# Feed-forward of a hybrid trunk: short down jobs after each of twelve pairs, in place of down segments between runs of pairs

## Chip, cores and metric

One core of one Trainium2 chip. The metric is the device time of one execution, in microseconds; the time before is the median of three runs.

## What is computed

One inference step of a four-layer trunk on 512 latent and 128 context tokens, 640 columns in all, width 1024. Each layer has a token mixer (layer 0 and 3 multi-scale pooling, layer 1 a gated linear recurrence, layer 2 differential attention) and then a gated feed-forward with a 3x3 depthwise convolution; norms are modulated by a conditioning vector. The change is in the feed-forward, which every layer has:

```python
D_FF = ((8 * D_MODEL // 3) + 127) // 128 * 128          # 2816
def conv_ffn(h, rows, cols, w_up, conv_w, conv_b, w_down):
    u = (h @ w_up).reshape(bsz, rows, cols, 2 * D_FF)
    u = depthwise 3x3 convolution of u (zero padding) + conv_b
    a, v = jnp.split(u, 2, axis=-1)
    return (jax.nn.silu(a) * v).reshape(bsz, n, D_FF) @ w_down
x = x + gt2 * conv_ffn(...)
```

## The kernel before

Everything lies transposed: 128 channels on the partitions, the 640 tokens in the free dimension. D_FF has 22 tiles of 128 channels. A **pair** p (0 to 21) is tile p of the `a` half and tile p of the `v` half of the up-projection. All weights go through **jobs**: a job makes one 128x640 result in PSUM. An up job runs over 8 tiles of h, so a pair is two up jobs, index p and 22 + p. A down job runs over some tiles of g (the gated product) for one of the eight output tiles o of x, and its result is added to x. Every float32 product is made of three fp32r products (high x high, high x low, low x high) in two halves of 320 columns: a job over k tiles is 6k matmuls.

The order of the jobs is written in `SEGMENTS` (L45) and turned into a list by `tile_plan`; every engine runs through the same list. Before, a layer's feed-forward is: ten pairs, eight down jobs over g tiles 0 to 7, eight pairs, eight down jobs over tiles 8 to 11, four pairs, eight down jobs over tiles 12 to 17, eight over tiles 18 to 21; 76 jobs. g lies in a ring of ten slots (pair p in slot p % 10).

What each engine does for job n:

- SyncE (SP) issues the transfer of the weights, as soon as the low part of job n - 4 has been made.
- ScalarE (ACT) rounds them (`high`, L815) three jobs ahead, in `ahead`.
- GpSimd (POOL) subtracts for the low part (L405).
- TensorE (PE), in `job`, waits for the low part and at L421 until job n - 4 has been used (`job_used`), since job n writes accumulator slot n % 4 (`SLOTS` is 4); then come the matmuls (L430).
- For an up job ACT copies the result times the centre tap (L1090) and VectorE (DVE) adds the other taps: twenty operations for the two halves of a pair together (L1543), the last of which on each side raises `job_used`. Among the taps of pair p DVE also gates pair p - 1 (L1505, after ACT's SiLU, L1076) and makes the low part of its g (L1509, after ACT's rounding, L1078). For the last pair of a run, ACT's `finish` and DVE's gate and low part follow at once.
- For a down job DVE adds the result to x (`add_x`, L1187).

Modulation **units**: the conditioning's linear map (128 columns a unit) is spread over the feed-forward jobs, one unit ahead of each of the first 56 jobs of layer 0 and the first 48 of layers 1 and 2; layer 3 has none. `ffn_mod` (L480), which PE runs ahead of job n, waits for slot n % 4 as well, multiplies the unit (L459) into a spare part of the slot, and for the unit of job n - 2 runs a pick (L492), once ACT has moved that unit (`move_unit`, L832).

Of the kernel before, what the change touches and what calls it, by code (L numbers as in the profile page):

```python
# [28 lines left out]
KT = D_MODEL // P  # L29
# [15 lines left out]
SEGMENTS = [("up", 0, 10), ("down", 0, 8), ("up", 10, 8), ("down", 8, 4), ("up", 18, 2), ("up", 20, 2),  # L45
            ("down", 12, 6), ("down", 18, 4)]
# [23 lines left out]
def tile_plan():  # L70

    plan = [("mod", 0, c, KT) for c in range(EARLY)]
    for layer, kind in enumerate(KINDS):
        if kind == 1:
            for h in range(HEADS):
                plan += [("hgrn_in", layer, part * HEADS + h, KT) for part in (0, 3, 4, 1, 2)]
            plan += [("hgrn_out", layer, o, KT) for o in range(KT)]
        elif kind == 2:
            for h in range(HEADS):
                plan += [("diff_in", layer, part * HEADS + h, KT) for part in (0, 1, 2)]  # L80
            plan += [("diff_out", layer, o, KT) for o in range(KT)]
        mods = ffn_mods(layer)
        for what, p0, n in SEGMENTS:
            if what == "up":
                jobs = [("up", layer, index, KT) for p in range(p0, p0 + n) for index in (p, NPAIR + p)]
            else:
                jobs = [("down", layer, (p0, n, o), n) for o in range(KT)]
            for job in jobs:
                if mods:
                    plan.append(mods.pop(0))  # L90
                plan.append(job)
        assert not mods
    return plan
# [52 lines left out]
def trunk(nc, dram):  # L146
    ctx = ExitStack()
    with ctx:
# [173 lines left out]
        def x_updates(k):  # L322
# [6 lines left out]
            return job_used, first[("up", layer - 1)] + 2 * NPAIR + KT * (sum(what == "down" for what, *_ in SEGMENTS) - 1)  # L329
# [15 lines left out]
        def segments(layer):  # L345


            n = first["up", layer]
            for what, p0, count in SEGMENTS:
                yield what, p0, count, n  # L350
                n += 2 * count if what == "up" else KT
# [58 lines left out]
        def _(pe):  # L410
# [112 lines left out]
            for layer, kind in enumerate(KINDS):  # L523
# [260 lines left out]
                for what, p0, count, n in segments(layer):  # L784
                    if what == "up":
                        for m in range(n, n + 2 * count):
                            if p0 == 0 and m == n:
                                pe.wait_ge(sqrt_done, 2 * layer + 2)
                            ffn_mod(m)
                            job(m, KT, lambda k: h_hi[:, k, :], lambda k: h_lo[:, k, :],  # L790
                                KT * split_norms[2 * layer + 1] if m == first["up", layer] else None)
                    else:
                        pe.wait_ge(g_ready, g_at + p0 + count)
                        for m in range(n, n + KT):
                            ffn_mod(m)
                            job(m, count, lambda k: g_hi[:, (p0 + k) % RING_G, :], lambda k: g_lo[:, (p0 + k) % RING_G, :])
# [4 lines left out]
        def _(act):  # L801
# [120 lines left out]
            for layer, kind in enumerate(KINDS):  # L922
# [147 lines left out]
                for what, p0, count, n in segments(layer):  # L1070
                    if what == "up":
                        def finish(d, side, slot):

                            if d >= 2:
                                act.wait_ge(g_ready, d - 1)
                            nc.scalar.activation(sil[side][:], acc_a[side][:], ACT.Silu).then_inc(silu_done, 1)  # L1076
                            act.wait_ge(gated, d + 1)
                            nc.scalar.activation(g_hi[:, slot, :], sil[side][:], ACT.Copy).then_inc(g_rounded, 1)  # L1078

                        for p in range(p0, p0 + count):  # L1080
                            done, pair = g_at + p, p % 2
                            for side in range(2):
                                m = n + 2 * (p - p0) + side
                                ahead(m)
                                act.wait_ge(job_done, m + 1)
                                move_unit(m)
                                if done >= 2:
                                    act.wait_ge(gated, done - 1)
                                c10 = p * 20 + side * 10
                                nc.scalar.activation((acc_a, acc_v)[side][pair][:], result[m % SLOTS], ACT.Identity,  # L1090
                                                     bias=conv[:, c10 + 9:c10 + 10],
                                                     scale=conv[:, c10 + 4:c10 + 5]).then_inc(center_done, 1)
                            if p > p0 or p0 == 20:

                                act.wait_ge(job_used, n + 2 * (p - p0) - 1)
                                finish(done - 1, 1 - pair, (p - 1) % RING_G)
                        if p0 != 18:

                            act.wait_ge(job_used, n + 2 * count - 1)
                            finish(g_at + p0 + count - 1, 1, (p0 + count - 1) % RING_G)  # L1100
                    else:
                        for m in range(n, n + KT):
                            ahead(m)
                            if unit_in(m) is not None:
                                act.wait_ge(job_done, m + 1)
                                move_unit(m)
# [7 lines left out]
        def _(dve):  # L1114
# [132 lines left out]
            for layer, kind in enumerate(KINDS):  # L1247
# [251 lines left out]
                for what, p0, count, n in segments(layer):  # L1499
                    if what == "up":  # L1500
                        def gate(d, side, used):

                            dve.wait_ge(job_used, used)
                            dve.wait_ge(silu_done, d + 1)
                            V.tensor_tensor(sil[side][:], sil[side][:], acc_v[side][:], ALU.mult).then_inc(gated, 1)  # L1505

                        def low_g(d, side, slot):
                            dve.wait_ge(g_rounded, d + 1)
                            V.tensor_tensor(g_lo[:, slot, :], sil[side][:], g_hi[:, slot, :].bitcast(F32),  # L1509
                                            ALU.subtract).then_inc(g_ready, 1)  # L1510

                        for p in range(p0, p0 + count):
                            done, pair = g_at + p, p % 2
                            m = n + 2 * (p - p0)
                            views = []
                            for side, dst in enumerate((acc_a[pair], acc_v[pair])):
                                u = result[(m + side) % SLOTS]
                                views.append((u[:, 0:N_SAMPLE].rearrange("p (r c) -> p r c", c=GRID_W),
                                              dst[:, 0:N_SAMPLE].rearrange("p (r c) -> p r c", c=GRID_W),
                                              u[:, N_SAMPLE:T], dst[:, N_SAMPLE:T], p * 20 + side * 10))  # L1520

                            taps = [(dy, dx) for dy in (-1, 0, 1) for dx in (-1, 0, 1) if (dy, dx) != (0, 0)]
                            for step, (dy, dx) in enumerate([("p", -1), ("p", 1)] + taps):
                                if p > p0 or p0 == 20:

                                    if step == 4:
                                        gate(done - 1, 1 - pair, m)
                                    if step == 7:
                                        low_g(done - 1, 1 - pair, (p - 1) % RING_G)
                                for side in range(2):  # L1530
                                    us, ds, up, dp, c10 = views[side]
                                    if step == 0:

                                        dve.wait_ge(center_done, 2 * done + side + 1)
                                        add_unit(m + side)
                                    if dy == "p":
                                        a, b = max(0, -dx), N_PROMPT - max(0, dx)
                                        src, out, w = up[:, a + dx:b + dx], dp[:, a:b], 4 + dx
                                    else:
                                        r0, r1 = max(0, -dy), ROWS - max(0, dy)  # L1540
                                        a, b = max(0, -dx), GRID_W - max(0, dx)
                                        src, out, w = us[:, r0 + dy:r1 + dy, a + dx:b + dx], ds[:, r0:r1, a:b], 4 + 3 * dy + dx
# [133 lines left out]
```

## Time and profile before

| | |
|---|---|
| median of 3 runs | 3514.69 us (3513.03 to 3518.75) |
| profiled execution | 3521.5 us, span 3519.7 us |
| mean granted TensorE clock | 0.954 |
| busy: PE / DVE / ACT / POOL | 92% / 56% / 29% / 24% |
| transfers | 306 MB, mean 87 GB/s |

A busy share is of the whole span. A matmul's row is longer (some 0.31 us) than the spacing at which PE issues them, so idle times of PE are read from one row's end to the next row's start, or from the starts. The granted clock is a share of 2.4 GHz: 1.00, or 0.50 at 1.2 GHz; between these a stretch has some of both.

### The profile page before, as it was taken

How to read it: one execution, taken by the hardware profiler on the slowest of the kernel's cores; microseconds unless marked ns; L12 is line 12 of the kernel's file. 1: busy time of each engine (PE TensorE's matmuls, PEld its weight loads, DVE VectorE, ACT ScalarE, POOL GpSimd, SP SyncE). 2: the span in 40 equal slices, each digit the busy share in tenths (PEclk: the TensorE clock that was granted, in tenths of full speed). 3: DMA queues.
4: the chain of work that ended last, by engine and by line, in shares of the span. 5: the costliest groups of instructions: out<-in, count | busy, mean ns of one | idle time of the engine just before them, and what ended most of it. 6: DMA issues, size and time to landing. Idle time of an engine off the chain costs nothing.

```text
span 3519.7 us, 54731 instructions
## 1 busy us (share of the span) xinstructions
PE 3227.1 (92%) x23328; PEld 3035.8 (86%) x23328; DVE 1974.5 (56%) x3582; ACT 1025.0 (29%) x1553; POOL 845.1 (24%) x388
## 2 busy tenths in 40 slices
PE   6899999898899968999999799988999998899997
PEld 5699989888888857999999688877999897799997
DVE  1386475356666642682854455525747563694863
ACT  2232232221111102332322355523323223332322
POOL 0122223321111102223233111121322331233232
PEclk8899999999999958999999999988999999899999
DMA  8133333211111101333322111112333312122121
GB/s 327 69 132 132 132 114 122 77 56 41 34 47 45 40 5 54 123 132 132 124 92 78 48 46 48 51 42 87 132 132 132 113 53 92 51 73 76 48 83 59
DMA packets 95714, 305.91 MB, mean 87 GB/s; under 512 B 11248, under 2 KB 19696, under 8 KB 94832
## 3 DMA queue, kind: packets, MB, share of 16 engines
q1 hardware_dynamic: 85104, 286.71, 23.0%
q10 hardware_dynamic: 10368, 15.70, 1.3%
q8 instruction: 185, 3.03, 0.3%
q14 instruction: 57, 0.47, 0.0%
HBM read 297.65 MB, written 4.72 MB: 86 GB/s over the span
## 4 chain that ended last, share of the span: by engine, by line
PE 84%; DVE 12%; ACT 2%; issue 1%; DMA 1%; SPq 0%; ACTq 0%; DVEq 0%
PE acc L430 55%; PE acc L447 10%; PE acc L413 3%; PE acc L459 3%; PE acc L502 2%; PE acc L634 2%; PE acc L635 2%; DVE hgrn_qf L1348 2%; PE acc L515 2%; PE acc L703 1%; PE acc L492 1%; DVE ffn_sq L1165 1%; DVE h_lo L1179 1%; DVE ffn_acc_v L1543 1%; DVE ffn_rstd L1153 1%; DVE ffn_acc_a L1543 1%
## 5 line engine op out<-in xcount | busy, mean ns | idle before, releaser
L405 POOL TENSOR_TENSOR w_lo<-w_raw,w_hi 128x1024 fp32r<-128x1024 f32 (+2 forms) x384 | 844.9, 2206 | 2637.4 <-ACT w_hi L815 2637.4
L430 PE MATMUL acc<-h_hi,w_hi 128*128 128x320 f32 x2816 | 891.2, 316 | 48.0 <-DVE h_lo L1179 48.0
L430 PE MATMUL acc<-h_lo,w_hi 128*128 128x320 f32 x2816 | 876.7, 311 | 0.0
L430 PE MATMUL acc<-h_hi,w_lo 128*128 128x320 f32 x2816 | 876.6, 311 | 0.0
L815 ACT ACTIVATE w_hi<-w_raw 128x1024 fp32r<-128x1024 f32 (+2 forms) x384 | 368.5, 964 | 815.9 <-DMA w_raw<-in_wall 393.4
L1543 DVE SCALAR_TENSOR_TENSOR ffn_acc_v<-acc,ffn_conv,ffn_acc_v 128x441 f32<-128x441 f32 (+3 forms) x880 | 541.2, 615 | 99.5 <-ACT ffn_acc_v L1090 99.5
L430 PEld LDWEIGHTS acc<-h_hi,w_hi 128*128 128x128 f32 x2816 | 534.1, 190 | 61.0 <-issue 30.6
L1543 DVE SCALAR_TENSOR_TENSOR ffn_acc_a<-acc,ffn_conv,ffn_acc_a 128x441 f32<-128x441 f32 (+3 forms) x880 | 542.3, 616 | 64.4 <-ACT ffn_acc_a L1090 54.5
L430 PE MATMUL acc<-g_hi,w_hi 128*128 128x320 f32 x1664 | 524.3, 315 | 24.8 <-DVE ffn_acc_a L1543 14.5
L430 PEld LDWEIGHTS acc<-h_lo,w_hi 128*128 128x128 f32 x2816 | 535.1, 190 | 0.0
L430 PEld LDWEIGHTS acc<-h_hi,w_lo 128*128 128x128 f32 x2816 | 534.4, 190 | 0.0
L430 PE MATMUL acc<-g_lo,w_hi 128*128 128x320 f32 x1664 | 519.4, 312 | 0.0
L430 PE MATMUL acc<-g_hi,w_lo 128*128 128x320 f32 x1664 | 519.2, 312 | 0.0
L447 PE MATMUL acc<-h_hi,w_hi 128*128 128x320 f32 x1024 | 335.9, 328 | 31.8 <-DVE h_lo L1179 25.6
L430 PEld LDWEIGHTS acc<-g_hi,w_hi 128*128 128x128 f32 x1664 | 317.7, 191 | 26.5 <-issue 15.7
L1187 DVE SCALAR_TENSOR_TENSOR x<-acc,mod,x 128x512 f32<-128x512 f32 (+1 forms) x288 | 144.3, 544 | 328.4 <-PE acc L430 328.4
L447 PE MATMUL acc<-h_hi,w_lo 128*128 128x320 f32 x1024 | 321.7, 314 | 0.0
L447 PE MATMUL acc<-h_lo,w_hi 128*128 128x320 f32 x1024 | 321.6, 314 | 0.0
L430 PEld LDWEIGHTS acc<-g_lo,w_hi 128*128 128x128 f32 x1664 | 317.5, 191 | 0.0
L430 PEld LDWEIGHTS acc<-g_hi,w_lo 128*128 128x128 f32 x1664 | 317.0, 191 | 0.0
L1128 DVE TENSOR_TENSOR mod<-acc,mod_b 128x2 f32<-128x2 f32 (+1 forms) x162 | 25.3, 156 | 452.4 <-ACT ffn_acc_v L1090 196.5
L447 PEld LDWEIGHTS acc<-h_hi,w_hi 128*128 128x128 f32 x1024 | 198.0, 193 | 39.3 <-issue 25.1
(190 smaller groups left out, 3623.4 us busy)
## 6 DMA issues: line engine op xcount, KB each, us to landing
w_raw<-in_wall SPq DMA_DIRECT2D x288, 512.0 KB, 4.0
mod_late<-in_wall SPq DMA_DIRECT2D x152, 512.0 KB, 3.3
mod_early<-in_wall SPq DMA_DIRECT2D x40, 512.0 KB, 8.0
w_raw<-in_wall SPq DMA_DIRECT2D x64, 256.0 KB, 2.9
w_raw<-in_wall SPq DMA_DIRECT2D x32, 384.0 KB, 3.0
box<-box_in ACTq DMA_DIRECT2D x2, 3008.0 KB, 16.4
x<-in_x SPq DMA_DIRECT2D x1, 2560.0 KB, 21.7
out_y<-pool_h SPq DMA_DIRECT2D x8, 320.0 KB, 3.0
```

Of the source, the lines that this page charges most:

```text
L405: nc.gpsimd.tensor_tensor(w_lo[j][:, 0:used], w_raw[j][:, 0:used], w_hi[j][:, 0:used].bitcast(F32), ALU.subtract).then_inc(lo_done, 1)
L413: mm = nc.tensor.matmul(out, a, b, start=(k == 0), stop=(k == len(terms) - 1), skip_group_check=skip)
L430: mm = nc.tensor.matmul(result[j][:, c0:c1], w, h, start=(k == 0 and u == 0), stop=(k == nk - 1 and u == 2))
L447: mm = nc.tensor.matmul(ps[:, c0:c1], w[j][:, wk], h[:, k, c0:c1], start=(k == 0 and u == 0), stop=(k == KT - 1 and u == 2), skip_group_ch ...
L459: mm = nc.tensor.matmul(out[q:q + 32, :], cond[:, kt, :], raw[:, kt * P:(kt + 1) * P], start=(kt < 4), stop=(kt >= 4), skip_group_check=True)
L502: mm = nc.tensor.matmul(result[0][:, c0:c1], ones_h[:], sq[kt % 2][:, c0:c1], start=(kt == 0), stop=(kt == KT - 1))
L515: mm = nc.tensor.transpose(dst[:, c * P:(c + 1) * P], src[:, c * P:(c + 1) * P], ident[:])
L634: nc.tensor.matmul(halves(acc[s], 1), kf[:, at], halves(qf, 1), start=True, stop=True)
L635: mm = nc.tensor.matmul(halves(acc[s], 0), kb[:, at], halves(qb, 0), start=True, stop=True)
L815: nc.scalar.activation(w_hi[j][:, 0:used], w_raw[j][:, 0:used], ACT.Copy).then_inc(hi_done, 1)
L1187: ins = V.scalar_tensor_tensor(out=x[:, o, c0:c1], in0=src[:, c0:c1], scalar=scalars[:, at + row:at + row + 1], in1=x[:, o, c0:c1], op0=AL ...
L1543: ins = V.scalar_tensor_tensor(out=out, in0=src, scalar=conv[:, c10 + w:c10 + w + 1], in1=out, op0=ALU.mult, op1=ALU.add)
```

## The change

`SEGMENTS` gives way to `FFN_ORDER`. After each of pairs 5 to 16 stand two down jobs over four tiles of g: tiles 0 to 3 after pairs 5 to 8, 4 to 7 after 9 to 12, 8 to 11 after 13 to 16. Then come pairs 17 to 21, eight down jobs over tiles 12 to 19 and eight over tiles 20 and 21. A layer has 84 jobs, with as many matmuls as before. All engines walk this one list. ACT now finishes pair p - 1 after copying pair p, whatever stands between, and the last pair after the second down job behind it; DVE gates a pair and makes its low part in the taps of the next pair, and for the last pair after the second and third down job. On DVE the taps of a pair stand ahead of the two add_x. The slots, `job`, `ffn_mod` and the rule by which units are placed (one ahead of each of the first jobs) stay.

```diff
-SEGMENTS = [("up", 0, 10), ("down", 0, 8), ("up", 10, 8), ("down", 8, 4), ("up", 18, 2), ("up", 20, 2),
-            ("down", 12, 6), ("down", 18, 4)]
+LAST_DOWN = (20, 2)
+def ffn_order():
+    chunks = {p0 + 5: (p0, 4) for p0 in (0, 4, 8)}
+    order, downs = [], []
+    for p in range(NPAIR):
+        order += [("up", p), ("up", NPAIR + p)]
+        if p in chunks:
+            downs += [("down", (*chunks[p], o)) for o in range(KT)]
+        order += downs[:2]
+        downs = downs[2:]
+    return order + [("down", (*chunk, o)) for chunk in ((12, 8), LAST_DOWN) for o in range(KT)]
...
 # PE
+                for n, what, index in ffn_jobs(layer):
+                    ffn_mod(n)
                     if what == "up":
+                        job(n, KT, lambda k: h_hi[:, k, :], lambda k: h_lo[:, k, :],
+                            KT * split_norms[2 * layer + 1] if n == first["up", layer] else None)
                     else:
+                        p0, count, o = index
+                        if o == 0:
+                            pe.wait_ge(g_ready, g_at + p0 + count)
+                        job(n, count, lambda k: g_hi[:, (p0 + k) % RING_G, :], lambda k: g_lo[:, (p0 + k) % RING_G, :])
...
 # ACT
+                for m, what, index in ffn_jobs(layer):
+                    ahead(m)
                     if what == "up":
+                        side, p = divmod(index, NPAIR)
+                        act.wait_ge(job_done, m + 1)
+                        move_unit(m)
...
+                        nc.scalar.activation((acc_a, acc_v)[side][p % 2][:], result[m % SLOTS], ACT.Identity, ...)
+                        if side and p:
+                            finish(p - 1)
                     else:
+                        if unit_in(m) is not None:
+                            act.wait_ge(job_done, m + 1)
+                            move_unit(m)
+                        if m == first["up", layer] + LAST_UP + 2:
+                            finish(NPAIR - 1)
...
 # DVE
+                for m, what, index in ffn_jobs(layer):
                     if what == "up":
+                        if index >= NPAIR:
+                            taps_of(index - NPAIR, m - 1)
                     else:
+                        dve.wait_ge(job_done, m + 1)
...
+                        add_unit(m)
+                        dve.wait_ge(job_used, m)
...
+                        add_x(o, result[m % SLOTS], mod[:, layer % 2, :], 2 * (40 + o)).then_inc(job_used, 1)
+                        if m == first["up", layer] + LAST_UP + 2:
+                            gate_up(NPAIR - 1)
+                        if m == first["up", layer] + LAST_UP + 3:
+                            low_g(NPAIR - 1)
```

## Rows read from the trace of the kernel before

**Rows 1.** The page's part 1: busy us, share of the span, instructions.
```profile
PE 3227.1 (92%) x23328; PEld 3035.8 (86%) x23328; DVE 1974.5 (56%) x3582; ACT 1025.0 (29%) x1553; POOL 845.1 (24%) x388
```

**Rows 2.** By stretch: length, busy PE, PEld, DVE, ACT, POOL (instructions), granted clock, DMA share, GB/s.
```profile
3023.00:3329.00 306.00, 306.00 (x2087) 306.00 (x2087) 221.66 (x389) 94.62 (x112) 109.64 (x44) 1.00 0.21 70
3434.00:3494.70 60.70, 60.07 (x408) 59.84 (x408) 17.66 (x34) 13.17 (x19) 19.51 (x13) 1.00 0.13 42
```

**Rows 3.** The chain that ended last, by time: start us, length us, what.
```profile
492.32 7.15 PE acc L430 x48
500.35 7.16 PE acc L430 x48
...
3020.73 308.12 PE acc L430 x2091
3341.52 80.42 PE acc L430 x528
```

**Rows 4.** Timeline of PE, layer 3, around pair 17: start us, us, idle before.
```profile
3328.67 0.31 PE L430 MATMUL acc<-g_hi,w_hi 128*128 128x320 f32 x1
...
3341.52 0.61 PE L430 MATMUL acc<-g_hi,w_hi 128*128 128x320 f32 x1 [5.65 <-DVE ffn_acc_a L1543]
```

**Rows 5.** The chain through that stretch, its start and end: start us, us.
```profile
3328.87 0.90 ACT ffn_acc_v L1090
...
3340.69 0.69 DVE ffn_acc_a L1543
```

**Rows 6.** Timeline of PE at the same place of layer 0.
```profile
520.33 0.64 PE L459 MATMUL acc<-mod_late,cond 128*32 128x128 f32 x16 [3.80 <-DVE ffn_acc_a L1543]
523.47 0.59 PE L492 MATMUL acc<-pick,mod_s 128*128 128x2 f32 x2 [2.50 <-ACT mod_s L832]
```

**Rows 7.** Busy time by stretch, columns as in rows 2.
```profile
523.50:533.50 10.00, 10.00 (x65) 9.61 (x66) 3.19 (x10) 1.51 (x4) 3.71 (x3) 0.77 0.29 100
623.00:635.00 12.00, 9.87 (x68) 9.63 (x67) 7.41 (x13) 4.53 (x6) 6.28 (x4) 1.00 0.19 56
1252.00:1310.00 58.00, 36.33 (x161) 34.54 (x162) 25.98 (x62) 0.74 (x1) 0.00 (x0) 0.50 0.02 5
1967.90:1971.60 3.70, 0.10 (x1) 0.02 (x1) 0.46 (x3) 1.99 (x4) 0.65 (x1) 1.00 0.45 142
1971.60:1981.60 10.00, 9.97 (x52) 9.17 (x53) 0.22 (x1) 1.96 (x3) 4.04 (x2) 0.83 0.30 107
3341.50:3351.50 10.00, 9.98 (x49) 10.00 (x50) 4.95 (x9) 3.57 (x6) 5.18 (x4) 0.70 0.37 115
3351.50:3426.00 74.50, 74.50 (x510) 74.50 (x509) 44.41 (x82) 21.31 (x25) 27.22 (x12) 1.00 0.24 82
```

**Rows 8.** Timeline of PE, layer 0, third job of the six-tile segment.
```profile
625.59 0.39 PE L430 MATMUL acc<-g_hi,w_hi 128*128 128x320 f32 x1 [2.13 <-DVE ffn_acc_a L1543]
```

**Rows 9.** Timeline of DVE in the stretch of rows 4: start us, us.
```profile
3337.42 0.81 DVE L1509 TENSOR_TENSOR g_lo<-ffn_sil,g_hi 128x640 fp32r<-128x640 f32 x1
```

**Rows 10.** Groups by line and shape, 3023 to 3329 us: busy us, mean ns.
```profile
L405 POOL TENSOR_TENSOR w_lo<-w_raw,w_hi 128x1024 fp32r<-128x1024 f32 x41 | 105.2, 2584 | 273.6 <-ACT w_hi L815 273.6
L815 ACT ACTIVATE w_hi<-w_raw 128x1024 fp32r<-128x1024 f32 x40 | 41.7, 1048 | 33.2 <-PE acc L430 33.2
L1509 DVE TENSOR_TENSOR g_lo<-ffn_sil,g_hi 128x640 fp32r<-128x640 f32 x16 | 18.1, 1134 | 0.8 <-ACT g_hi L1078 0.8
```

**Rows 11.** The same, 3434 to 3496 us, layer 3's last down segments.
```profile
L1187 DVE SCALAR_TENSOR_TENSOR x<-acc,mod,x 128x512 f32<-128x512 f32 x16 | 12.0, 750 | 42.0 <-PE acc L430 42.0
L405 POOL TENSOR_TENSOR w_lo<-w_raw,w_hi 128x512 fp32r<-128x512 f32 x8 | 10.4, 1298 | 24.1 <-ACT w_hi L815 24.1
L1187 DVE SCALAR_TENSOR_TENSOR x<-acc,mod,x 128x128 f32<-128x128 f32 x16 | 5.5, 342 | 0.0
L815 ACT ACTIVATE w_hi<-w_raw 128x512 fp32r<-128x512 f32 x8 | 5.1, 632 | 29.9 <-PE acc L430 29.9
```

**Rows 12.** Transfers: issues by line, KB each, median us to landing.
```profile
w_raw<-in_wall SPq DMA_DIRECT2D x64, 256.0 KB, 2.9
```

More of the change, by code:

```diff
@@ L43 @@
 RING_G = 10
-SEGMENTS = [("up", 0, 10), ("down", 0, 8), ("up", 10, 8), ("down", 8, 4), ("up", 18, 2), ("up", 20, 2),
-            ("down", 12, 6), ("down", 18, 4)]
+LAST_DOWN = (20, 2)
[8 more added lines that the diff above has]
+        downs = downs[2:]
+    assert not downs
+    return order + [("down", (*chunk, o)) for chunk in ((12, 8), LAST_DOWN) for o in range(KT)]
+FFN_ORDER = ffn_order()
 RANGES = [(0, N_SAMPLE, 0), (N_SAMPLE, T, 1)]
@@ L82, in tile_plan @@
         mods = ffn_mods(layer)
[L83 to L91, printed above, removed]
+        for what, index in FFN_ORDER:
+            if mods:
+                plan.append(mods.pop(0))
+            plan.append((what, layer, index, KT if what == "up" else index[1]))
         assert not mods
@@ L328, in x_updates @@
             layer = k // 2
-            return job_used, first[("up", layer - 1)] + 2 * NPAIR + KT * (sum(what == "down" for what, *_ in SEGMENTS) - 1)
+            return job_used, first[("up", layer - 1)] + len(FFN_ORDER) - KT
         def unit_slot(g):
@@ L343, in trunk, with ffn_jobs, up_job @@
         box_in = nc.inline_tensor(box_matrices(), "box_in").ap()
[L345 to L351, printed above, removed]
+        def ffn_jobs(layer):
+            return [(first["up", layer] + i, what, index) for i, (what, index) in enumerate(FFN_ORDER)]
+        LAST_UP = max(i for i, (what, _) in enumerate(FFN_ORDER) if what == "up")
+        def up_job(layer, p):
+            return first["up", layer] + FFN_ORDER.index(("up", p))
         block = ctx.enter_context(nc.Block())
@@ L783, in _ @@
                 g_at = NPAIR * layer
-                for what, p0, count, n in segments(layer):
+                pe.wait_ge(sqrt_done, 2 * layer + 2)
+                for n, what, index in ffn_jobs(layer):
+                    ffn_mod(n)
                     if what == "up":
[L786 to L791, printed above, removed]
-                    else:
[L793 to L796, printed above, removed]
+                        job(n, KT, lambda k: h_hi[:, k, :], lambda k: h_lo[:, k, :],
+                            KT * split_norms[2 * layer + 1] if n == first["up", layer] else None)
+                    else:
+                        p0, count, o = index
+                        if o == 0:
+                            pe.wait_ge(g_ready, g_at + p0 + count)
+                        job(n, count, lambda k: g_hi[:, (p0 + k) % RING_G, :], lambda k: g_lo[:, (p0 + k) % RING_G, :])
             norm(2 * DEPTH, NJOBS)
@@ L1069, in _ @@
                 g_at = NPAIR * layer
-                for what, p0, count, n in segments(layer):
-                    if what == "up":
[L1072 to L1100, printed above, removed]
-                    else:
[L1102 to L1106, printed above, removed]
@@ new lines, in finish @@
+                def finish(p):
+                    d, pair = g_at + p, p % 2
+                    act.wait_ge(job_used, up_job(layer, NPAIR + p) + 1)
+                    if d >= 2:
+                        act.wait_ge(g_ready, d - 1)
+                    nc.scalar.activation(sil[pair][:], acc_a[pair][:], ACT.Silu).then_inc(silu_done, 1)
+                    act.wait_ge(gated, d + 1)
+                    nc.scalar.activation(g_hi[:, p % RING_G, :], sil[pair][:], ACT.Copy).then_inc(g_rounded, 1)
@@ new lines, in _ @@
+                for m, what, index in ffn_jobs(layer):
+                    ahead(m)
+                    if what == "up":
+                        side, p = divmod(index, NPAIR)
+                        done = g_at + p
+                        act.wait_ge(job_done, m + 1)
+                        move_unit(m)
+                        if done >= 2:
+                            act.wait_ge(gated, done - 1)
+                        c10 = p * 20 + side * 10
+                        nc.scalar.activation((acc_a, acc_v)[side][p % 2][:], result[m % SLOTS], ACT.Identity,
+                                             bias=conv[:, c10 + 9:c10 + 10],
+                                             scale=conv[:, c10 + 4:c10 + 5]).then_inc(center_done, 1)
+                        if side and p:
+                            finish(p - 1)
+                    else:
+                        if unit_in(m) is not None:
[3 more added lines that the diff above has]
+                            finish(NPAIR - 1)
@@ L1498, in _ @@
                 g_at = NPAIR * layer
-                for what, p0, count, n in segments(layer):
-                    if what == "up":
[L1501 to L1542, printed above, removed]
-                                    ins = V.scalar_tensor_tensor(out=out, in0=src, scalar=conv[:, c10 + w:c10 + w + 1],
-                                                                 in1=out, op0=ALU.mult, op1=ALU.add)
-                                    if step == 9:
-                                        ins.then_inc(job_used, 1)
-                                    else:
-                                        ins.then_inc(dve_step, 1)
-                                        steps[0] = steps[0] + 1
-                                    if step < 9 and not (step == 0 and side == 0):
-                                        dve.wait_ge(dve_step, steps[0] - 1)
-                                    if step == 8 and side == 1:
-                                        dve.wait_ge(dve_step, steps[0])
-                        if p0 != 18:
-                            last = g_at + p0 + count - 1
-                            gate(last, 1, n + 2 * count)
-                            low_g(last, 1, (p0 + count - 1) % RING_G)
-                    else:
-                        dve.wait_ge(job_used, n)
-                        dve.wait_ge(mod_ready, mods_ready(layer, CHUNKS_MOD))
-                        for o in range(KT):
-                            m = n + o
-                            dve.wait_ge(job_done, m + 1)
-                            if unit_in(m) is not None:
-                                dve.wait_ge(mod_moved, EARLY // BATCH + unit_in(m) - EARLY + 1)
-                            add_unit(m)
-                            add_x(o, result[m % SLOTS], mod[:, layer % 2, :], 2 * (40 + o)).then_inc(job_used, 1)
@@ new lines, in gate_up, with low_g @@
+                def gate_up(p):
+                    pair = p % 2
+                    dve.wait_ge(job_used, up_job(layer, NPAIR + p) + 1)
+                    dve.wait_ge(silu_done, g_at + p + 1)
+                    V.tensor_tensor(sil[pair][:], sil[pair][:], acc_v[pair][:], ALU.mult).then_inc(gated, 1)
+                def low_g(p):
+                    dve.wait_ge(g_rounded, g_at + p + 1)
+                    V.tensor_tensor(g_lo[:, p % RING_G, :], sil[p % 2][:], g_hi[:, p % RING_G, :].bitcast(F32),
+                                    ALU.subtract).then_inc(g_ready, 1)
@@ new lines, in taps_of @@
+                def taps_of(p, m):
+                    done, pair = g_at + p, p % 2
+                    views = []
+                    for side, dst in enumerate((acc_a[pair], acc_v[pair])):
+                        u = result[(m + side) % SLOTS]
+                        views.append((u[:, 0:N_SAMPLE].rearrange("p (r c) -> p r c", c=GRID_W),
+                                      dst[:, 0:N_SAMPLE].rearrange("p (r c) -> p r c", c=GRID_W),
+                                      u[:, N_SAMPLE:T], dst[:, N_SAMPLE:T], p * 20 + side * 10))
+                    taps = [(dy, dx) for dy in (-1, 0, 1) for dx in (-1, 0, 1) if (dy, dx) != (0, 0)]
+                    for step, (dy, dx) in enumerate([("p", -1), ("p", 1)] + taps):
+                        if p and step == 4:
+                            gate_up(p - 1)
+                        if p and step == 7:
+                            low_g(p - 1)
+                        for side in range(2):
+                            us, ds, up, dp, c10 = views[side]
+                            if step == 0:
+                                dve.wait_ge(center_done, 2 * done + side + 1)
+                                add_unit(m + side)
+                            if dy == "p":
+                                a, b = max(0, -dx), N_PROMPT - max(0, dx)
+                                src, out, w = up[:, a + dx:b + dx], dp[:, a:b], 4 + dx
+                            else:
+                                r0, r1 = max(0, -dy), ROWS - max(0, dy)
+                                a, b = max(0, -dx), GRID_W - max(0, dx)
+                                src, out, w = us[:, r0 + dy:r1 + dy, a + dx:b + dx], ds[:, r0:r1, a:b], 4 + 3 * dy + dx
+                            ins = V.scalar_tensor_tensor(out=out, in0=src, scalar=conv[:, c10 + w:c10 + w + 1],
+                                                         in1=out, op0=ALU.mult, op1=ALU.add)
+                            if step == 9:
+                                ins.then_inc(job_used, 1)
+                            else:
+                                ins.then_inc(dve_step, 1)
+                                steps[0] = steps[0] + 1
+                            if step < 9 and not (step == 0 and side == 0):
+                                dve.wait_ge(dve_step, steps[0] - 1)
+                            if step == 8 and side == 1:
+                                dve.wait_ge(dve_step, steps[0])
@@ new lines, in _ @@
+                dve.wait_ge(mod_ready, mods_ready(layer, 40 if layer == 0 else CHUNKS_MOD))
+                for m, what, index in ffn_jobs(layer):
+                    if what == "up":
+                        if index >= NPAIR:
+                            taps_of(index - NPAIR, m - 1)
+                    else:
+                        o = index[2]
+                        dve.wait_ge(job_done, m + 1)
+                        if unit_in(m) is not None:
+                            dve.wait_ge(mod_moved, EARLY // BATCH + unit_in(m) - EARLY + 1)
+                        add_unit(m)
+                        dve.wait_ge(job_used, m)
+                        dve.wait_ge(mod_ready, mods_ready(layer, CHUNKS_MOD))
+                        add_x(o, result[m % SLOTS], mod[:, layer % 2, :], 2 * (40 + o)).then_inc(job_used, 1)
[3 more added lines that the diff above has]
+                            low_g(NPAIR - 1)
```

## Prediction

> **What bounds the kernel now.** I read the page's busy shares first [rows 1]: TensorE (PE) is busy 92% of the span, VectorE (DVE) 56%. Shares over the whole span mix stages, so the second view was the table by stretch [rows 2]: in the unbroken up run of layer 3 PE is busy 306.00 of 306.00 us at clock 1.00, while DVE is busy 222 us, 72%. In this stage PE is the bound and nothing is left to fill. The chain that ended last gives PE's unit costs [rows 3]: 308.12 us for 2091 matmuls is 0.1474 us each, so 7.07 us for an up job (48 matmuls) and 3.54 us for a down job over four tiles (24). With a modulation unit ahead of it an up job starts 8.03 us after the last one, so a unit and its pick cost 0.96 us.
>
> Third, I looked for PE's idle time inside the feed-forward. Each layer has two holes, both where two down jobs follow an up pair: the one at the four-tile down segment after pair 17 [rows 4, 6] and the one at the six-tile segment after pair 21 [rows 8]. After the eight-tile segment's first two jobs there is none; two jobs of 7 us cover it. The chain through the hole of layer 3 [rows 5] says why. The first down job starts right behind pair 17, at 3328.67, and the two first ones are 48 matmuls; the third, at 3341.52, needs the accumulator slot of pair 17's first up job. SLOTS is 4, job n uses slot n % 4 and waits at L421 until job n - 4 is used. That slot comes free only when ScalarE (ACT) has copied the pair (L1090), and DVE has made its twenty taps (L1543) with the gate (L1505) and the low half of g (L1509) of the pair before in between: 3328.67 to 3341.52 is 12.85 us for work that two short down jobs (7.07 us) don't cover. In an up run the next pair covers it (14.1 us), with 1.3 us to spare. So this **tap chain of 12.9 us after each pair** is the latency that the order of jobs has to hide.
>
> **The change, part by part.**
>
> *What it moves.* After each of pairs 5 to 16 stand two four-tile down jobs, then the next pair. Numbered n, n+1 (up), n+2, n+3 (down), n+4 (next up): job n+4 needs the slot of job n, free 12.9 us after n+1 ends, and PE has only n+2 and n+3 to do meanwhile. That is the hole after pair 17 [rows 4], twelve times a layer, 48 times in all. DVE's order is the same: it takes the taps of a pair first and adds the two down results to x afterwards, so the added add_x (1.09 us each [rows 11]) stand behind the release that PE waits for, and DVE has time then. The wait is in ffn_mod when a unit stands ahead of the job, else in job; behind it PE's whole queue stands, with units and picks. DVE and ACT wait for PE next, so nothing gives the time back.
>
> *Idle per hole, no unit on the down jobs.* Row: 5.65 us [rows 4], plus 0.16 because the row takes the last matmul as 0.31 long while one is issued each 0.147: 5.8 us. *With units:* row 3.80 [rows 6], plus 0.16: 4.0 us; the units on the two down jobs lie in the hole. The second wait there, 2.50 us for the moved unit (L832), doesn't come back: in the old order ACT stands in the finish of the same pair, whose SiLU needs the taps; in the new one it finishes the pair before, needs only DVE's gate halfway through the taps, and then moves the unit. Count: units go to the first 56 jobs of layer 0, 48 of layers 1 and 2, none in layer 3. So 11 + 9 + 9 = 29 holes have units, 1 + 3 + 3 + 12 = 19 have none. 19 x 5.8 + 29 x 4.0 = 110 + 116 = **226 us**.
>
> *The chain gets a little longer.* In the hole's rows L1509 took 0.81 us [rows 9], with GpSimd (POOL) idle; in the up run it takes 1.134 [rows 10]. In the new hole ACT rounds the weights of job n+5 right after g (1.05 us [rows 10]), and POOL's subtraction (2.58 us) then lies beside L1509. 0.3 x 48 = 14 us; bounds 0 and 0.5 x 48 = 24.
>
> *The clock.* During the hole of layer 3 the granted clock falls, and in the 10 us behind it it is 0.70 [rows 7]: of its two levels, 2.4 and 1.2 GHz, 6 us at the lower, 3.0 us lost. The chain gives 80.42 us for the 528 matmuls behind it, where 0.1474 each makes 77.8: 2.6. Layer 0: 0.77, 2.3 us. Behind an idle of 3.6 us at layer 2's attention 0.83, 1.7 us; behind 2.13 us none (1.00). For the 19 holes of 5.8 us I take 2.6 (bounds 1.7 and 3.0), nearest to the row of 5.65; for the 29 of 4.0 us 2.0, between 1.7 and 2.3 (bounds 0 and 2.35). 49 + 58 = **107 us**.
>
> *What it takes away.* The old holes: 5.8 + 2.6 after pair 17 and 2.3 after pair 21 in layer 3; in the others 4.0 + 2.5 + 2.3 and 2.3 [rows 6 to 8]. 10.7 + 3 x 11.1 = **44 us**. The new end has none: two eight-tile jobs (14.1 us) cover pair 21's taps, and its own g is finished among jobs two and three of eight, some 35 us before the two-tile segment asks for it.
>
> *Eight more jobs a layer.* Matmuls are as many as before (176 tiles of down). New are 8 weight transfers, ACT roundings, POOL subtractions and add_x in each layer, all smaller. The last eight jobs have two tiles, 12 matmuls, 1.77 us each. Rows for four tiles: rounding 0.63, subtraction 1.30, add_x 1.09 [rows 11], transfer of 256 KB 2.9 us [rows 12]. Each step is under 1.77 by itself, and a transfer is asked for four jobs (7.1 us) ahead; so 0, upper bound 1 us a job, 32 us. The early pairs are as they were. The other waits (chunk's g, the ring's slots, modulation) are met before PE gets to them: a chunk needs the g of a pair two before, which is finished in the taps of the pair between.
>
> *Sum.* 226 + 14 + 107 - 44 = 303 us. The profiled execution took 3521.5 us (span 3519.7), 0.2% above the median 3514.69; so 3825 on it, **3818 on the median**.
>
> **The rivals.**
>
> *The clock holds.* The low stretch behind the 4.0 us holes, and behind the others, doesn't come, as none came behind 2.13 us. Then 226 + 14 - 44 = 196: 3711 us. Against it: every idle of 3.6 us and over that I read has it.
>
> *The interleaving covers the taps: faster.* One stage's DVE work beside another's PE work. It decides at one point: if the slot came free within the two down jobs (7.1 to 9.0 us after the pair), there would be no new hole and the old ones go: 3514.7 - 44 = 3471. For it: DVE is 72% busy in the up run and 29% in the last down segments [rows 2], so that spreading looks right. Against it: 12.9 us of chain is latency of one pair, not load, and the same two jobs didn't cover it [rows 4, 6].
> The Trainium skill (Perfetto Trace Analysis, Optimization Strategy) says that a kernel whose most-contended engine changes over time may gain by interleaving those regimes. By that rule this rival would be the likeliest, and the sum -44 us in place of +303; the trace disagrees, as PE is full at 306.00 of 306.00 us in the up run [rows 2] and the most-contended engine is PE in both regimes.
>
> *The clock stays low through the whole next pair.* With a hole in each cycle PE would run the up pair at half speed: 14.1 us lost in place of some 2, so 226 + 14 - 44 + 48 x 14.1 = 873: 4388. For it: in the last head of the recurrence, with holes one after another, the clock stood at 0.50 for 58 us [rows 7]. Against: behind single holes it is back at 1.00 from 3351.5 [rows 7], in a stretch as dense as the coming pair.
>
> **How the numbers follow.** Forecast 0.89, clock holds 0.05, covered 0.03, stays low 0.03. The range: low end 226 + 19 x 1.7 - 44 = 214, 3729; high end 226 + 24 + 19 x 3.0 + 29 x 2.35 + 32 - 44 = 363, 3878. I give 3735 to 3870. About 0.2% is what a measurement of this kernel can tell from no change; only the covered case is not slower: slower 0.96, within 0.2% 0.01, faster 0.03.
>
> **What would show it.** In the changed kernel's trace: 48 idle stretches of PE ahead of L430 (with units: ahead of L459), released by DVE at L1543, twelve a layer, 4 us with units and 6 without; the first up job behind each slower, with granted clock near 0.7 to 0.8 over 10 us; no hole at the eight-tile segment; PE busy without a gap in the two-tile one. It is wrong if those holes are short or missing, if another wait stands there (ACT's rounding, a weight transfer), or if the layer with no units doesn't lose the most.

## Result and profile after

| | before | after |
|---|---|---|
| median of 4 runs | 3513.87 us | 3809.7 us (3799.8 to 3814.44) |
| ratio | | 1.0832, 95% interval 1.0818 to 1.0846 |
| profiled execution | 3521.5 us, span 3519.7 | 3799.8 us, span 3798.0 |
| mean granted clock | 0.954 | 0.930 |

The change makes the kernel 296 us slower; forecast were 303 us (3818). The page's part 1 after the change, against [rows 1]: of the 278 us by which the profiled executions differ, 75 are longer busy time of PE for the same 23328 matmuls, and the other 203 are time in which PE is idle.

```profile
PE 3302.0 (87%) x23328; PEld 3103.8 (82%) x23328; DVE 2024.0 (53%) x3646; ACT 1026.5 (27%) x1585; POOL 865.2 (23%) x420
```

Who PE waited for in the changed kernel (waiting line, releaser; us in total, times, longest):

```profile
PE acc L472 <- DVE ffn_acc_a L1546: 121.8, 29, 4.4
PE acc L443 <- DVE ffn_acc_a L1546: 113.2, 19, 6.0
PE acc L443 <- DVE h_lo L1184: 48.0, 28, 8.3
```

L472 is the unit's matmul (L459 before), L443 the job's (L430), L1546 the taps (L1543). The first two rows are the holes: 29 with units and 19 without, 48 in all; the feed-forward has no others released by the taps. The third row is at the start of each layer's feed-forward, and the kernel before has the same one.

One hole of layer 3, after pair 5, on three engines (start us, us, idle before):

```profile
3302.94 1.15 DVE L1514 TENSOR_TENSOR g_lo<-ffn_sil,g_hi 128x640 fp32r<-128x640 f32 x1
...
3301.05 5.39 POOL L418 TENSOR_TENSOR w_lo<-w_raw,w_hi 128x1024 fp32r<-128x1024 f32 x3 [9.11 <-ACT w_hi L826]
...
3307.37 0.61 PE L443 MATMUL acc<-h_hi,w_hi 128*128 128x320 f32 x1 [5.98 <-DVE ffn_acc_a L1546]
```

Beside [rows 4] and [rows 9]: the hole is 5.98 us where the one after pair 17 was 5.65, because L1514 now lies beside POOL's subtractions and takes 1.15 us in place of 0.81. The holes with units are 4.2 us (3.80 in [rows 6]), and L1514 takes 1.2 us in them. The second wait of [rows 6], for the moved unit, is gone.

Busy time by stretch (columns as in rows 2): layer 3's whole feed-forward after and before, then 10 us behind a hole without units and behind one with them:

```profile
3198.60:3773.40 574.80, 498.15 (x3168) 492.31 (x3168) 331.51 (x588) 143.27 (x186) 164.91 (x81) 0.91 0.17 55
```

```profile
3007.80:3494.70 486.90, 474.32 (x3168) 470.79 (x3168) 320.73 (x572) 142.78 (x178) 162.29 (x73) 0.98 0.19 65
```

```profile
3307.40:3317.40 10.00, 10.00 (x51) 10.00 (x52) 2.43 (x5) 0.15 (x1) 0.00 (x0) 0.72 0.09 29
319.00:329.00 10.00, 10.00 (x83) 9.41 (x75) 2.45 (x7) 1.11 (x3) 1.30 (x1) 0.83 0.24 79
```

Layer 3, the one without units, is 574.8 us in place of 486.9: 88 of the 296 us; the feed-forwards of the other three layers are 66 to 69 us longer. The granted clock behind these two holes is 0.72 and 0.83, near the 0.70 and 0.83 of [rows 7].

### The profile page after: what moved, and what is told of

It is laid out like the page before. It is cut to its first block, busy times and chain, and to the rows that moved or that the text cites. A ratio compares the mean times of both kernels' runs of the same rounds, so it can differ in the third digit from the quotient of the medians.

```text
span 3798.0 us, 55143 instructions
## 1 busy us (share of the span) xinstructions
PE 3302.0 (87%) x23328; PEld 3103.8 (82%) x23328; DVE 2024.0 (53%) x3646; ACT 1026.5 (27%) x1585; POOL 865.2 (23%) x420
## 4 chain that ended last, share of the span: by engine, by line
PE 71%; DVE 22%; ACT 3%; issue 2%; DMA 1%; SPq 0%; ACTq 0%; DVEq 0%
PE acc L443 45%; PE acc L460 9%; DVE ffn_acc_v L1546 6%; DVE ffn_acc_a L1546 5%; PE acc L426 3%; PE acc L515 2%; PE acc L472 2%; PE acc L647 2%; PE acc L648 2%; DVE hgrn_qf L1353 2%; PE acc L528 1%; DVE g_lo L1514 1%; PE acc L716 1%; DVE ffn_sq L1170 1%; ACT ffn_acc_v L1101 1%
## 5 line engine op out<-in xcount | busy, mean ns | idle before, releaser
L418 POOL TENSOR_TENSOR w_lo<-w_raw,w_hi 128x1024 fp32r<-128x1024 f32 (+2 forms) x416 | 865.0, 2088 | 2902.2 <-ACT w_hi L826 2902.1
L443 PE MATMUL acc<-h_hi,w_hi 128*128 128x320 f32 x2816 | 930.8, 331 | 161.2 <-DVE ffn_acc_a L1546 113.2
L443 PE MATMUL acc<-h_lo,w_hi 128*128 128x320 f32 x2816 | 910.7, 323 | 0.0
L443 PE MATMUL acc<-h_hi,w_lo 128*128 128x320 f32 x2816 | 908.4, 323 | 0.0
L443 PEld LDWEIGHTS acc<-h_hi,w_hi 128*128 128x128 f32 x2816 | 568.4, 202 | 178.6 <-POOL w_lo L418 92.9
L1546 DVE SCALAR_TENSOR_TENSOR ffn_acc_v<-acc,ffn_conv,ffn_acc_v 128x441 f32<-128x441 f32 (+3 forms) x880 | 543.4, 618 | 184.3 <-ACT ffn_acc_v L1101 184.3
L1546 DVE SCALAR_TENSOR_TENSOR ffn_acc_a<-acc,ffn_conv,ffn_acc_a 128x441 f32<-128x441 f32 (+3 forms) x880 | 544.4, 619 | 181.8 <-ACT ffn_acc_a L1101 172.7
L443 PEld LDWEIGHTS acc<-h_lo,w_hi 128*128 128x128 f32 x2816 | 568.7, 202 | 0.0
L443 PEld LDWEIGHTS acc<-h_hi,w_lo 128*128 128x128 f32 x2816 | 565.1, 201 | 0.0
L443 PE MATMUL acc<-g_hi,w_hi 128*128 128x320 f32 x1664 | 521.4, 313 | 10.3 <-DVE g_lo L1217 8.5
L443 PE MATMUL acc<-g_lo,w_hi 128*128 128x320 f32 x1664 | 515.7, 310 | 0.0
L443 PE MATMUL acc<-g_hi,w_lo 128*128 128x320 f32 x1664 | 515.6, 310 | 0.0
L460 PE MATMUL acc<-h_hi,w_hi 128*128 128x320 f32 x1024 | 335.4, 328 | 30.9 <-DVE h_lo L1184 25.3
L443 PEld LDWEIGHTS acc<-g_hi,w_hi 128*128 128x128 f32 x1664 | 314.1, 189 | 10.9 <-DVE g_lo L1217 8.6
L460 PE MATMUL acc<-h_hi,w_lo 128*128 128x320 f32 x1024 | 321.0, 313 | 0.0
L460 PE MATMUL acc<-h_lo,w_hi 128*128 128x320 f32 x1024 | 320.9, 313 | 0.0
L1192 DVE SCALAR_TENSOR_TENSOR x<-acc,mod,x 128x512 f32<-128x512 f32 x352 | 177.7, 547 | 267.0 <-PE acc L443 263.4
L443 PEld LDWEIGHTS acc<-g_lo,w_hi 128*128 128x128 f32 x1664 | 314.2, 189 | 0.0
L443 PEld LDWEIGHTS acc<-g_hi,w_lo 128*128 128x128 f32 x1664 | 313.7, 189 | 0.0
L460 PEld LDWEIGHTS acc<-h_hi,w_hi 128*128 128x128 f32 x1024 | 197.3, 193 | 38.2 <-issue 24.5
```

The costliest lines, as they stand in the source:

```text
L418: nc.gpsimd.tensor_tensor(w_lo[j][:, 0:used], w_raw[j][:, 0:used], w_hi[j][:, 0:used].bitcast(F32), ALU.subtract).then_inc(lo_done, 1)
L443: mm = nc.tensor.matmul(result[j][:, c0:c1], w, h, start=(k == 0 and u == 0), stop=(k == nk - 1 and u == 2))
L460: mm = nc.tensor.matmul(ps[:, c0:c1], w[j][:, wk], h[:, k, c0:c1], start=(k == 0 and u == 0), stop=(k == KT - 1 and u == 2), skip_group_ch ...
L1192: ins = V.scalar_tensor_tensor(out=x[:, o, c0:c1], in0=src[:, c0:c1], scalar=scalars[:, at + row:at + row + 1], in1=x[:, o, c0:c1], op0=AL ...
L1546: ins = V.scalar_tensor_tensor(out=out, in0=src, scalar=conv[:, c10 + w:c10 + w + 1], in1=out, op0=ALU.mult, op1=ALU.add)
```

## Experiments

Theory: what costs is the tap chain of an up pair (ACT's copy and DVE's twenty taps with a gate and a low half among them), wherever the two jobs after the pair are shorter than it. Rivals: what else came with the change (weights of more jobs, the finish of a pair within the next one, the new end), a fixed price for each switch between up and down, and the clock alone. Each experiment alters the changed kernel.

**1. The twelve bursts undone, the rest kept.**

```diff
-    chunks = {p0 + 5: (p0, 4) for p0 in (0, 4, 8)}
+    chunks = {9: (0, 8), 17: (8, 4)}
     for p in range(NPAIR):
         order += [("up", p), ("up", NPAIR + p)]
         if p in chunks:
-            downs += [("down", (*chunks[p], o)) for o in range(KT)]
-        order += downs[:2]
-        downs = downs[2:]
+            order += [("down", (*chunks[p], o)) for o in range(KT)]
```

> The changed kernel with one part undone: the down jobs over tiles 0 to 11 stand in two segments again (eight tiles after pair 9, four tiles after pair 17); the finish of a pair within the next pair, and the new end (eight jobs over tiles 12 to 19, eight over 20 and 21), stay. Theory (the tap chain is uncovered wherever an up pair is followed by two short down jobs): one hole a layer is left, after pair 17, 4.3 us with units and 6.1 without, and some 2 us of clock for each: 3 x 4.3 + 6.1 + 7 = 26 us of stalls where the kernel before has 44, so about 3496 us, a little faster than before. Rival (the finish in the next pair, or the two-tile jobs at the end, cost the time): it stays well above 3514, up to some 3800.

Measured: 3496.8 us (3494.48 to 3500.72), ratio to the kernel before 0.9959 (0.9944 to 0.9974). PE's waits on the taps:

```profile
PE acc L469 <- DVE ffn_acc_a L1543: 11.6, 3, 3.9
PE acc L440 <- DVE ffn_acc_a L1543: 5.7, 1, 5.7
```

Four holes are left, one a layer. The whole loss is in the bursts; the new end and the later finish are a small gain by themselves (0.4%).

**2. The first half's taps first.** In pairs 5 to 16 of the changed kernel, same order of jobs:

```diff
+SIDE_FIRST = range(5, 17)
...
+                    if p in SIDE_FIRST:
+                        order = [2, 0, 3, 1, 4, 5, 6, 7, 8, 9]
+                        for side in range(2):
+                            dve.wait_ge(center_done, 2 * done + side + 1)
+                            add_unit(m + side)
+                            for at, step in enumerate(order):
+                                if side and p and at == 5:
+                                    gate_up(p - 1)
+                                if side and p and at == 8:
+                                    low_g(p - 1)
...
+                                if at == 9:
+                                    ins.then_inc(job_used, 1)
```

> The changed kernel in its order of jobs; only in pairs 5 to 16 DVE makes the ten taps of the first half (while PE still runs the second up job of the pair) ahead of those of the second half, in place of taking turns. The first slot then comes free about when the pair ends and the second some 9 us later, under the two down jobs and the next up job (14 us). Theory (the release of the slots alone): all 48 holes and their low clock go, about 3470 us, below the kernel before. Rival (the weights of the next up job, ScalarE's finish or the eight more jobs a layer hold PE): nothing of the 296 us comes back, about 3800; if DVE's longer taps bind, holes of 1 to 3 us are left, 3520 to 3650.

Measured: 3474.81 us (3471.43 to 3477.31), ratio to the kernel before 0.9895 (0.988 to 0.9909). Of PE's waits for the taps one is left, 0.3 us in layer 3, for the second half of pair 5. Layer 3's up pairs with their bursts, by stretch, and the chain from that wait on, one up job behind the first burst:

```profile
3030.00:3340.00 310.00, 309.71 (x2112) 309.47 (x2111) 255.22 (x401) 93.97 (x121) 115.84 (x57) 1.00 0.24 76
```

```profile
3078.76 366.33 PE acc L444 x2496
```

The order of jobs, with all its transfers, weights and adds, is kept, and 335 us come back by an earlier release of one slot a pair. 366.33 us for 2496 matmuls is 0.1468 each, the 0.1474 of [rows 3]: PE at its full rate through bursts and end. The rivals about weights, the finish and extra jobs fall.

**3. Both.** Experiment 1's order, with `SIDE_FIRST = (17,)`.

> The order of the first experiment (two down segments in the middle, the new end) with the first half's taps first in pair 17 alone. Theory: no uncovered tap chain is left anywhere in the feed-forward, all 44 us of the old stalls go: 3470 us, 1.2% faster than the kernel before. Rival (the old holes are held by something else too, such as the unit's move): 3496 or more.

Measured: 3474.59 us (3466.55 to 3477.5), ratio 0.9897 (0.9881 to 0.9914). One wait on taps is left:

```profile
3295.17 0.39 PE L441 MATMUL acc<-g_hi,w_hi 128*128 128x320 f32 x1 [2.62 <-DVE ffn_acc_v L1551]
```

It is in layer 3, after pair 17. By DVE's timeline the taps of pair 16 ran until 3281.4 there, so those of pair 17's first half (6.06 us) couldn't use the time of its second up job, and the second half came late. Otherwise the old holes are gone. Experiments 2 and 3 are level, about 1% faster than the kernel before: which of these two orders one takes no longer matters once the chain is covered.

**4. The holes filled.**

```diff
+FILL = (36, 24)
...
                 if n >= SLOTS:
                     pe.wait_ge(job_used, n - (SLOTS - 1))
+                for _ in range(fill):
+                    nc.tensor.matmul(result[j][:, 0:T // 2], h_hi[:, 0, 0:P], h_hi[:, 1, 0:T // 2], start=True, stop=True)
...
+                            fill=FILL[unit_in(n) is not None] if p0 < 12 and o % 2 else 0)
```

> The changed kernel, with needless matmuls (36 of 320 columns, or 24 where units stand on the down jobs; they are overwritten) ahead of the second down job after each of pairs 5 to 16, so that PE works through most of each hole and idles under 1 us. The release of the slots doesn't move. Theory: the granted clock no longer falls behind the holes, and the part of the loss that is clock comes back: 80 to 107 us, about 3715 us; the rest, 48 tap chains, stays. Rival (the holes alone make the 296 us and the low clock behind them costs nothing): 3810 as before, or above if the needless matmuls delay anything.

Measured: 3713.95 us (3711.77 to 3717.74), ratio 1.0577 (1.0562 to 1.0593), 96 us below the changed kernel; each set against the kernel before as timed beside it, 92. Its waits on the taps, the hole of layer 3's pair 5, and the stretch of layer 3 with all bursts:

```profile
PE acc L475 <- DVE ffn_acc_a L1550: 22.9, 29, 1.5
PE acc L446 <- DVE ffn_acc_a L1550: 13.9, 19, 0.8
```

```profile
3245.13 0.39 PE L446 MATMUL acc<-h_hi,w_hi 128*128 128x320 f32 x1 [0.76 <-DVE ffn_acc_a L1550]
```

```profile
3205.00:3655.00 450.00, 440.83 (x2989) 438.03 (x2988) 272.69 (x477) 112.57 (x142) 141.30 (x66) 1.00 0.19 61
```

The changed kernel in the same 450 us:

```profile
3205.00:3655.00 450.00, 375.73 (x2353) 371.33 (x2352) 252.58 (x449) 109.56 (x140) 126.03 (x61) 0.90 0.18 57
```

PE still waits 48 times for the taps, but never idles long, and the granted clock is 1.00 throughout. The trace tells the two parts apart: the four feed-forwards, each from its first up matmul to its last down matmul, take 2097 us before, 2387 in the changed kernel and 2298 here. So of their 290 us some 89 are clock and 201 the holes themselves, less the old ones.

**5. The same down jobs in bursts of four.**

```diff
-    chunks = {p0 + 5: (p0, 4) for p0 in (0, 4, 8)}
+    chunks = {p0 + 6: (p0, 4) for p0 in (0, 4, 8)}
...
-        order += downs[:2]
-        downs = downs[2:]
+        if p % 2 == 0:
+            order += downs[:4]
+            downs = downs[4:]
```

> The changed kernel with the same 24 four-tile down jobs of a layer in bursts of four after pairs 6, 8, 10, 12, 14 and 16, in place of bursts of two after twelve pairs; everything else is kept. Theory (each place where an up pair is followed by short down jobs uncovers one tap chain, whatever follows): 24 holes in place of 48, each ahead of the third down job of a burst: 16 x 4.3 with units and 8 x 6.1 without, 118 us, some 43 us of clock, less the old 44: 3630 us. Rival (the cost goes with the down jobs that stand between pairs, by their transfers, their weights or their adds to x): 24 such jobs a layer stay, so 3810 stays; or, if the four jobs together cover the chain (14 us), no hole and 3470.

Measured: 3647.38 us (3645.66 to 3650.02), ratio 1.0377 (1.0362 to 1.0393).

```profile
PE acc L444 <- DVE ffn_acc_a L1547: 54.3, 8, 6.8
PE acc L473 <- DVE ffn_acc_a L1547: 49.4, 13, 3.8
PE acc L506 <- DVE ffn_acc_a L1547: 15.0, 3, 5.0
```

24 holes, 118.7 us in the rows, each at the third down job of a burst; half the holes, and 44% of the loss. The total was 17 us above the expectation. With the 0.16 us a hole that a row leaves out the idle time is 123 us where 118 were expected. By the granted clock behind the 24 holes, priced as in the next section, some 52 us were lost where 43 were expected; what is left of the 17 us is within the spread of the runs. The holes without units are 6.8 us long; the low half of g took 1.96 us in the one whose DVE timeline I read.

**6. Longer down jobs in bursts of two.**

```diff
-    chunks = {p0 + 5: (p0, 4) for p0 in (0, 4, 8)}
+    chunks = {7: (0, 6), 13: (6, 6)}
```

> The changed kernel with longer down jobs in the bursts of two: six tiles of g each, after eight pairs (7 to 10 and 13 to 16), tiles 0 to 11 as before in 16 jobs in place of 24; the end is kept. The two jobs cover 10.6 us without units and 12.5 with, of a tap chain of 13.2 to 13.4. Theory (hole = chain less cover): 32 holes as before in number two thirds, but only 0.8 us each in 22 of them and 2.6 in 10: 44 us, hardly any low clock, less the old 44: 3510 to 3527 us, level with the kernel before. Rival (a fixed price for each switch between up and down): 32 of 48 holes' cost, about 3510 + 200 = 3710.

Measured: 3518.1 us (3511.83 to 3527.82, 10 runs), ratio 1.0013 (1.0001 to 1.0024).

```profile
PE acc L443 <- DVE ffn_acc_a L1546: 24.8, 10, 2.5
PE acc L472 <- DVE ffn_acc_a L1546: 16.7, 22, 1.2
```

32 switches from up to down and back, level with the kernel before: the holes have shrunk to 2.5 and 0.8 us, by what the two jobs are longer. Against experiments 2 and 3 this is 43 us slower, and the rows of its holes make 41.5. Nothing is left over that a fixed price for a switch could be.

## Why the prediction was right

*The place and the count.* 48 holes, 29 with units and 19 without, released by the taps, and none at the new end. Experiments 1, 2 and 6 show the rule on which this rested, hole = chain less the two jobs behind the pair: fewer pairs followed by short jobs, a shorter chain, longer jobs, and the loss goes each time by the amount worked out (3496 expected and 3496.8 measured; 3470 and 3474.8; 3510 to 3527 and 3518.1). Experiment 5 shows it too, 17 us off (3630 and 3647.4).

*Idle time.* 226 + 14 us were forecast. The rows give 121.8 + 113.2 = 235.0, and with the 0.16 us a hole that a row leaves out, 243. The 14 us for L1509 beside POOL were right in kind and a little small: 0.33 us in the holes without units and 0.39 in those with, 0.3 assumed. That is the difference of 3 us.

*The clock.* 107 us were forecast; filling the holes gave back 89 in the feed-forwards, 92 by the runs' times. This is the term that was mis-sized: 1.9 us a hole in place of 2.2. Over the 10 us behind each hole the granted clock is 0.79 in the mean of the 29 with units and 0.78 in that of the 19 without. Read as the prediction read it, one minus the clock as time lost, this makes 2.1 and 2.2 us a hole, 102 in all: the 2.6 for the long holes came from one stretch, with 0.70, and behind the 19 long holes of the changed kernel it lies between 0.69 and 0.86. The reading itself is also some 10% too high. PE's rows behind the hole shown above, at the lower level:

```profile
3307.78 0.47 PE L443 MATMUL acc<-h_lo,w_hi 128*128 128x320 f32 x1
...
3309.91 0.47 PE L443 MATMUL acc<-h_hi,w_hi 128*128 128x320 f32 x1
```

There are eight matmuls from one start to the other, 0.266 us each. At full clock it is 0.147, so a microsecond at the lower level costs 0.45 us and not 0.5. The 102 us become 92, near the 89 and 92 of experiment 4. The prediction had this difference in its own rows: 3.0 us by the clock and 2.6 by the chain, for the same stretch.

*What was taken away.* 44 us of old stalls were forecast. With all taps covered, the feed-forwards of experiments 2 and 3 take 2055 and 2056 us, 42 and 41 below the 2097 before; in experiment 3, 2.6 us of it are a hole that is left. By the medians it is 36 us (3474.8 and 3474.6 against 3510.4). The rest of the kernel, whose work no experiment alters, took 1406 to 1423 us in the eight profiled executions, so that medians can't settle a few us.

*The sum.* In the feed-forwards 243 + 89 - 42 = 290 us, as measured there (2387 less 2097). Against the forecast 303 the idle time is 3 us more, the clock's loss 18 less, and 2 us less of old stalls were taken away. The median moved by 296; that the forecast lies only 7 us from it is in part the spread of the rest of the kernel.

*More jobs.* Taken at nothing, with 32 us as the bound; experiment 2 carries all eight more jobs a layer and is level with experiment 3, which has none.

*The rivals.* The clock didn't hold and didn't stay low through the next pair. The interleaving didn't cover the taps, and experiment 2 shows under which condition the order costs nothing: once the chain is out of the way it runs 335 us faster. But it doesn't win by it either; it is level with experiment 3, whose down jobs stand in segments, since PE was full in the up runs before.

## What to carry to other kernels

Before work is interleaved to balance two engines, ask for the latency that the slots have to cover, not for the busy shares: with four accumulator slots, the two jobs after a pair must be as long as the work that frees the pair's first slot. That is one subtraction on the chain of waits at one existing place, and it gave the idle time of this change within 2%. To shorten such a chain, let the consumer finish what is already there (here the first half) before it takes turns with what comes later; and price each repeated hole with the clock behind it, here some 1.9 us on holes of 4 to 6.

## What the runs showed of the hardware

The subtraction for the low half of g has two SBUF operands on DVE, and its time depends on POOL: 0.81 or 0.82 us with no subtraction of POOL under way at its start, 1.15 in the hole above, 1.96 in experiment 5, and in experiment 2 up to 3.07. There the row of layer 3 that follows began 0.26 us after the start of a run of three subtractions on POOL, shown merged; the first of them takes 2.41 us:

```profile
3092.15 2.83 DVE L1515 TENSOR_TENSOR g_lo<-ffn_sil,g_hi 128x640 fp32r<-128x640 f32 x1
...
3091.89 5.50 POOL L419 TENSOR_TENSOR w_lo<-w_raw,w_hi 128x1024 fp32r<-128x1024 f32 x3 [9.07 <-ACT w_hi L827]
```

It ends 0.68 us after that first subtraction. So it is throughout the changed kernel: 80 of the 88 low halves begin while a subtraction runs on POOL, and each of the 80 ends 0.68 or 0.69 us after the end of that subtraction; the other 8 take 0.82. The taps, which read one operand from PSUM, keep their 0.67 us beside POOL. The Trainium skill (SBUF — State Buffer, SBUF: two separate sides) says that a DVE operation with two SBUF inputs and a GpSimd operation that reads SBUF lock each other out for a whole instruction. The rows fit that: the low half waits out what is left of the subtraction, so its time depends on when it begins. In the hole above it began 1.89 us after a subtraction of 2.36 us had, and so lost only 0.33 us.

The clock fell behind every one of the 48 holes of 4.2 to 6.0 us, and behind none of the 48 that were filled to within 1.5 us. In experiment 6 it fell behind three of the ten holes of 2.3 to 2.5 us. With some 1.9 us of clock, a hole of 4.2 us costs nearly half as much again as its idle time.
